# Feeding TensorE a gated hybrid block's weights as whole fp32 on the two column halves, instead of as hi and lo parts

## What was changed

The splitting goes: `w_hi`, `w_lo`, `round_units`, `split_units`, their semaphores and the `PLAIN` list. The freed room goes to the ring: 16 slots of one unit (64 KB in each partition, where `raw`, `w_hi` and `w_lo` had 32 + 16 + 16). SP starts one 0.5 MB transfer for each unit, as soon as TensorE has done with the unit 16 before it. The tile (two units) stays the clock of the steps.

Own and heads products: for each unit the matmul of k = 0 goes to the first 64 PSUM partitions and the one of k = 1 to the last 64, both whole fp32 with a stationary operand of 64 columns. The two halves are summed where hi and lo were. "Two" and "one" units take one whole fp32 matmul where they took three of fp32r. Activations are kept once, as fp32 columns: the DVE instructions that made the lo parts are gone, and ACT and DVE share what ACT made alone for x, mem and pm. The bias matmul reads `bm_raw` directly, with 64 columns.

```diff
-RAW = 4
-SPLIT = 4
+RAW = 16
...
-            def load(t):
-                if t >= RAW:
-                    sp.wait_ge(s_lo, splits(UNITS * (t - RAW + 1)))
-                    for unit in range(UNITS * (t - RAW), UNITS * (t - RAW + 1)):
-                        if plain[unit]:
-                            sp.wait_ge(s_mm, unit + 1)
-                src = stream[t] if t < shared else w_out[t - shared]
-                sp.dma_start(raw[:, t % RAW, :], src).then_inc(s_raw[t % RAW], 16)
+            def load(unit):
+                if unit >= RAW:
+                    sp.wait_ge(s_mm, unit - RAW + 1)
+                src = stream[unit] if unit < shared else w_out[unit - shared]
+                sp.dma_start(raw[:, unit % RAW, :], src).then_inc(s_raw[unit % RAW], 16)
...
+                pe.wait_ge(s_raw[unit % RAW], (unit // RAW + 1) * 16)
+                w = [raw[:, unit % RAW, k * GC:(k + 1) * GC] for k in range(HK)]
+                half = [slice(k * CHUNK, (k + 1) * CHUNK) for k in range(HK)]
+                first, final = i == 0, i == g.units - 1
+                if g.kind == "own":
+                    y = stationary.get(g.name, xs)
+                    for k in range(HK):
+                        last = pe.matmul(acc[half[k], g.banks[0], :], y[:, i * HK + k, :], w[k], start=first,
+                                         stop=final and not (g.gate and k == 0))
+                    if g.gate and final:
+
+                        row = int(g.name[4:]) * 4 + g.j
+                        one = ident[0:KT, row:row + 1].broadcast_to([KT, CHUNK])
+                        last = pe.matmul(acc[half[0], g.banks[0], :], one, bm_raw[:, :], start=False, stop=True)
+                elif g.kind == "heads":
+                    for n, b in enumerate(g.banks):
+                        for k in range(HK):
+                            last = pe.matmul(acc[half[k], b, 0:MHD], pm[:, i * HK + k, 2 * g.j + n, :],
+                                             w[k][:, n * MHD:(n + 1) * MHD], start=first, stop=final)
                 else:
...
+                            last = pe.matmul(acc[:, b, :], a, w[k], start=kt == 0, stop=kt == g.kts - 1)
...
-            def round_units(t):
-                act.wait_ge(s_raw[t % RAW], (t // RAW + 1) * 16)
...
-                    act.activation(w_hi[:, k % SPLIT, :], raw[:, t % RAW, n * UC:(n + 1) * UC], ACT.Copy).then_inc(s_hi, 1)
...
-            def split_units(t):
...
-                    dve.tensor_tensor(w_lo[:, k % SPLIT, :], raw[:, t % RAW, n * UC:(n + 1) * UC],
-                                      w_hi[:, k % SPLIT, :].bitcast(F32), ALU.subtract).then_inc(s_lo, 1)
```

## What the kernel has to compute

```
xn   = rmsnorm(x);  memn = rmsnorm(mem)                    # 256 x 2048 each
parts = split(xn @ w_in)                                   # inputs and gates of four branches, 1024 wide
y_ssm  = glu(gelu(ssm(s_u)))    * silu(s_z)                # complex state space scan, then w_glu
y_conv = conv3(c_c * c_h) * c_b * silu(c_z)
y_att  = sliding_window_attention(a_q, a_k, a_v) * silu(a_z)
y_mem  = cross_attention(m_q, memn @ w_mem_kv)  * silu(m_z)
merged = sum_b sigmoid(xn @ w_merge[b] + b_merge[b]) * (y_b @ w_branch[b])
out = x + merged @ w_out
```

## The kernel as it stood

| | |
|---|---|
| time, median of 3 runs | 800.89 us (798.5 to 801.46) |
| profiled execution, span of its slowest core (first to last instruction) | 799.3 us |
| spans of the 8 cores | 785.3 to 799.3 us |
| TensorE matmul busy, DVE busy, ACT busy, POOL busy | 658.2, 667.7, 524.3, 230.8 us |
| read from HBM by the core | 229.17 MB, 288 GB/s over the span |

### Its profile

How to read it: one execution, slowest core, us unless ns; L and a number is a source line. 1 busy time by engine, 2 the same in 40 slices (tenths; PEclk the granted TensorE clock), 3 DMA queues, 4 the chain that set the end, 5 groups by cost and what they waited for, 6 DMA issues and landing times.

```text
span 799.3 us, 8763 instructions; the slowest of 8 cores (785.3 to 799.3 us)
## 1 busy us (share of the span) xinstructions
PE 658.2 (82%) x2998; PEld 471.6 (59%) x2998; DVE 667.7 (84%) x690; ACT 524.3 (66%) x650; POOL 230.8 (29%) x200
## 2 busy tenths in 40 slices
PE   1578999699998999875898999877685985987886
PEld 1446877587766778763565667644353643654553
DVE  3798889477878888879978867898999699788896
ACT  3886887577677778664677778854253444587764
POOL 4560000003003030319118640498829204000000
PEclk9799999899999999987999999999698998899999
DMA  8999999999999999985798999977388598899995
GB/s 273 321 295 335 326 304 318 294 288 335 301 337 323 291 297 309 305 262 194 212 305 278 338 340 327 328 257 254 135 284 282 163 289 285 260 320 338 326 338 180
DMA packets 33868, 230.79 MB, mean 289 GB/s; under 512 B 3648, under 2 KB 5968, under 8 KB 6176
## 3 DMA queue, kind: packets, MB, share of 16 engines
q1 hardware_dynamic: 31120, 226.77, 86.8%
q10 hardware_dynamic: 2496, 1.86, 1.1%
q0 software_dynamic: 208, 1.60, 0.6%
HBM read 229.17 MB, written 1.05 MB: 288 GB/s over the span
## 4 chain that ended last, share of the span: by engine, by line
PE 27%; DMA 26%; DVE 18%; issue 11%; POOL 9%; ACT 8%; SPq 0%; DVEq 0%; ACTq 0%; POOLq 0%
DMA raw<-in_stream 21%; DVE w_lo L1149 12%; PE acc L612 6%; PE acc L613 5%; ACT w_hi L873 5%; PE acc L637 4%; PE acc L638 3%; PE acc L639 3%; DMA mem_rows<-in_mem 3%; DVE own_w L1406 2%; POOL own_z L1645 2%; PE side L724 2%; DMA raw<-in_w_out 1%; PE acc L609 1%; POOL hist L1604 1%
## 5 line engine op out<-in xcount | busy, mean ns | idle before, releaser
L1149 DVE TENSOR_TENSOR w_lo<-raw,w_hi 128x1024 fp32r<-128x1024 f32 x403 | 523.2, 1341 | 102.3 <-ACT w_hi L873 99.5
L873 ACT ACTIVATE w_hi<-raw 128x1024 fp32r<-128x1024 f32 x403 | 409.6, 1053 | 243.4 <-DMA raw<-in_stream 101.8
L612 PE MATMUL acc<-w_hi,xs 128*128 128x512 f32 x450 | 202.0, 449 | 56.3 <-DVE w_lo L1149 48.4
L613 PE MATMUL acc<-w_lo,xs 128*128 128x512 f32 x450 | 185.0, 411 | 0.0
L612 PEld LDWEIGHTS acc<-w_hi,xs 128*128 128x128 f32 x450 | 89.6, 199 | 105.6 <-DVE w_lo L1149 70.9
L613 PEld LDWEIGHTS acc<-w_lo,xs 128*128 128x128 f32 x450 | 89.9, 200 | 18.9 <-issue 3.1
L637 PE MATMUL acc<-w_hi,x_parts 128*128 128x512 f32 x144 | 60.3, 418 | 18.5 <-DVE w_lo L1149 16.1
L476 POOL TENSOR_SCALAR stat<-stat 128x2 f32<-128x2 f32 (+4 forms) x5 | 2.0, 391 | 248.8 <-ACT junk L991 125.3
L638 PE MATMUL acc<-w_lo,x_parts 128*128 128x512 f32 x144 | 58.4, 406 | 0.0
L639 PE MATMUL acc<-w_hi,x_parts 128*128 128x512 f32 x144 | 58.4, 405 | 0.0
L637 PEld LDWEIGHTS acc<-w_hi,x_parts 128*128 128x128 f32 x144 | 27.9, 194 | 30.9 <-DVE w_lo L1149 19.8
(11 more groups left out here) (333 smaller groups left out, 993.2 us busy)
## 6 DMA issues: line engine op xcount, KB each, us to landing
raw<-in_stream SPq DMA_DIRECT2D x204, 1024.0 KB, 8.1
raw<-in_w_out SPq DMA_DIRECT2D x8, 1024.0 KB, 8.6
x_rows<-in_x SPq DMA_DIRECT2D x2, 1024.0 KB, 8.8
mem_rows<-in_mem SPq DMA_DIRECT2D x1, 2048.0 KB, 27.5
bc<-in_ssm_bc POOLq DMA_DIRECT2D x1, 1536.0 KB, 13.0
line_dram<-line ACTq DMA_DIRECT2D x1, 768.0 KB, 20.3
bias<-line_dram ACTq DMA_DIRECT2D x2, 256.0 KB, 11.5
x_res<-in_x_own ACTq DMA_DIRECT2D x1, 256.0 KB, 8.8
```

The costliest lines, as they stand in the source:

```text
L612: pe.matmul(o, y, hi, start=first, stop=False)
L613: last = pe.matmul(o, y, lo, start=False, stop=final and not g.gate)
L873: act.activation(w_hi[:, k % SPLIT, :], raw[:, t % RAW, n * UC:(n + 1) * UC], ACT.Copy).then_inc(s_hi, 1)
L1149: dve.tensor_tensor(w_lo[:, k % SPLIT, :], raw[:, t % RAW, n * UC:(n + 1) * UC], w_hi[:, k % SPLIT, :].bitcast(F32), ALU.subtract).then_in ...
```

## A guess before measuring

Before, the bound alternated between stream and DVE's splitting; after, TensorE would bound units 24 to 127 and the stream the end. 58.6 + 209 + 131 + 336 + 6.7 = 741 us, predicted 742, range 708 to 790.

## On the chip

Faster: a run takes 8.1% less time than it did.

The changed kernel takes 736.38 us against 799.69 us for the kernel before in the same set. The ratio is 0.9188, with a 95% interval of 0.9121 to 0.9255. The forecast was 742 us. The profiled execution took 735.0 us with a span of 733.2 us. In some executions of every kernel the cores of one die (0 to 3 or 4 to 7) show a lower granted clock and take longer; the ratios leave these out, and for kernels with hardly an execution free of it the spans of the quicker cores are given.

A forecast was written before the change was run, and what follows sets the result against it.

The forecast's parts named there:

- Stretch 1: Start to unit 24, the first "two" unit: paced by landing of x, mem and 25 units, 58.6 us.
- The halves run side by side: Own and heads units: two fp32 matmuls on column halves overlap, 0.9 us per unit; rival in series 1.8, 957 us, chance 0.14.
- the formula: Whole time once TensorE is the bound: 366 + 328 u, u being an own unit's time; slower than before from 1.32 us.
- A record takes 0.45 us: TensorE: one fp32 record of 512 columns takes 0.45 us, two make one fp32 matmul of 0.90.
- stretch 2: Units 24 to 127: TensorE becomes the bound, 209 us against a stream of 165.
- stretch 3: Units 128 to 199: 131 us against a stream of 114; unit 200 starts at 398 us with the ring full.
- 14.4 us at edges: Units 24 to 127: where two own units stand between full-width ones, one more 0.45 us slot, for 32 pairs.
- 64 changes of mode: Units 24 to 127: going between a half and the full array costs about 0.1 us each, 6.4 us.
- the fast rival: TensorE loses nothing at edges and changes, 188 us for units 24 to 127, stream at 337 GB/s: 712 us, chance 0.08.
- stretch 4: Units 200 to 423: the stream is the bound, 110.9 MB at 330 GB/s, 336 us; TensorE needs 276.
- no loss for small transfers: Stream in 0.5 MB transfers: no rate lost; rival of 5% lost, 17 us, 759 us, chance 0.05.
- The scan chain: POOL's scan, step 136 to L828 at step 159: 85 us against 73 of stream; TensorE waits 12 us, covered by the ring.

The follow-up runs named there:

- e2: Kernel after, but the first half of each group's units goes to the lower column half and the rest to the upper: 872.79 us, ratio 1.0898.
- e1: Kernel after, but both k rows of a unit go to one column half, even units left and odd right: 745.79 us, ratio 0.9309.
- e8: Kernel after, with 28 of the 32 u and km units skipping the second operand's product of their second k row: 712.02 us, ratio 0.8892.
- e7: Kernel after, with 1 MB transfers into 8 two-unit slots, each row two 4 KB pieces: 737.55 us, ratio 0.9209.
- e3: Kernel after, with 1 MB transfers into 8 two-unit slots, one 8 KB piece per partition: 727.28 and 728.21 us, ratio 0.9097.
- e9: Kernel after, with ScalarE's pass over the weights put back whole, VectorE's on 512 of 1024 columns, 14 slots: median 767.92 us.
- e5: Kernel after, with ScalarE's and VectorE's passes over the weights put back, results never read, 14 slots: 792.34 us profiled, median 808.62.
- e12: Kernel after, with only the 32 u and km units split again, 1 MB transfers in 8 KB rows, 6 slots: 733.44 us, ratio 0.9105.

## Looking back

### Why the prediction was right, and where it wasn't

- *Stretch 1, 58.6 us, set by what has landed.* 62.2, and by another cause. The prediction let ScalarE wait for mem until near 45 us and said that its next results are first needed near unit 24. TensorE needed one at once. The chain of the kernel after and TensorE in order of time:

```profile
21.02 23.78 DMA mem_rows<-in_mem
51.81 9.98 PE L563 MATMUL acc<-raw,xs 128*64 128x512 f32 x32 [13.13 <-DVE cb L1104]
```

  mem is started behind 16 transfers, at 21.02 us, and lands at 44.8. ScalarE, which works in order, waits for it ahead of the copy (L819) that VectorE needs to empty a bank (L1104), and TensorE stands idle for 13.13 us with weights in the ring. What mem at the head of the queue would give wasn't tried.
- *The halves run side by side.* Right: u came out at 0.93 us (eight records in 1.86 us, from 71.69 to 73.55), as L750 and L828 had suggested. In series it is 1.8 (e2). One kernel lies on each side of the break-even at u = 1.32: the kernel after, and e2, for whose 873 us the formula gives (872.8 - 366) / 328 = 1.55 and whose trace has 1.54 us for an own unit on average.
- *A record takes 0.45 us.* It takes 0.43: in the kernel after (its rows stand beside those of e1) four records take 1.71 us from 74.52 to 76.23. The row that the 0.45 was read from the earlier trace rows ends with a change to another form, L764. That is 8 us of stretch 2 (172 for its products, not 180) and 5 of stretch 3.
- *"Matmuls start in order", so 14.4 us at edges.* Wrong. A unit near the end, which waited for its landing, shows it. Kernel after, TensorE in order of time in windows that end at 725.379, 725.381, 725.84 and 725.90 us (the last figure counts the records started by then):

```profile
725.37 0.61 PE L563 MATMUL acc<-raw,m_t 128*64 128x512 f32 x1 [0.18 <-DMA raw<-in_w_out]
725.37 0.65 PE L563 MATMUL acc<-raw,m_t 128*64 128x512 f32 x2 [0.18 <-DMA raw<-in_w_out]
725.37 1.04 PE L563 MATMUL acc<-raw,m_t 128*64 128x512 f32 x3 [0.18 <-DMA raw<-in_w_out]
725.37 1.08 PE L563 MATMUL acc<-raw,m_t 128*64 128x512 f32 x4 [0.18 <-DMA raw<-in_w_out]
```

  Two records had started by 725.381, and until 725.80 no third: first both halves' first records, then both second ones, though the program issues both records of one half ahead of the other's. e1 shows the same over four records. There is no edge slot. The Trainium skill (TensorE: Matmul & The Clock Gate, Part 3: Packing small matmuls) says that matmuls keep program order in their starts; on two column halves the trace and e1 don't agree.
- *64 changes of mode at 0.1 us, 6.4 us.* Too little. From 71.69 to 77.18 us pass 5.49 us; four records' time on the halves and eight on the full array make 12 x 0.43 = 5.16, which leaves 0.33 for two changes, 0.17 each. With 0.43 for a full record, L750 and L828 leave 0.17 and 0.15 too: the record's wrong size had hidden it. The Trainium skill (TensorEngine Tiling, Key Properties) says that a change of tiling mode drains TensorE, and the trace agrees, with the 0.17 us that the prediction had estimated by it. Stretch 2 is then 172 for the products, about 12 for some 70 changes (side matmuls bring a few more) and 4 for the side matmuls themselves: 188, with no wait left. That the fast rival also had 188 is luck: it had 0.45 for a record and nothing for changes.
- *Stretch 3, 131 us.* 123: 5 us by the record's size, the rest by fewer waits.
- *"Unit 200 starts at 398 us, and the ring is full."* Wrong in both. Unit 200 starts at 373.6. Just before it, four units of az and the 16 of vm pass in 21.4 us (338.38 to 359.74), in which the stream brings 13.6 units; then TensorE waits for a landing:

```profile
359.74 13.97 PE L583 MATMUL acc<-raw,x_cols_own 128*128 128x512 f32 x32 [0.32 <-DMA raw<-in_stream]
```

  From 373.6 to 727.8 us at 333 GB/s 118 MB came in, where 110.9 were left by the sum, so 3 of the 16 slots were full, not 16. That is the 18 us by which stretch 4 came out longer. It pays back most of the 29 us of stretches 2 and 3, and that is luck: the ring is drained by which units stand ahead of unit 200, not by how early it starts, as e8 shows: there it starts 24 us earlier still, and the end comes 23 us earlier. With stretches 2 and 3 as forecast and the ring as found, the same sum gives 58.6 + 209 + 131 + 354 + 6.7 = 759.
- *Rate 330 GB/s, no loss for small transfers.* The rate was 333. "No loss" is wrong by 2.3%, 8 us, and by another cause than weighed: e7 clears the number of transfers, e3 and e7 together show the length of the pieces. The Trainium skill (DMA: Bandwidth & Descriptors, Rules for kernel authors) asks for 1 MiB or more per transfer; e7 does that and gains nothing, so the trace doesn't agree with the size as the cause.
- *The scan chain, 85 us, a wait of 12 at L828.* The chain took 62 us (492.42 to 554.65), and L828's successor, L775, starts only at 565.44, without a wait for it. The durations of the earlier trace rows were those of GpSimd beside VectorE's splitting: in the kernel after the step takes 1.05 us, beside half a pass 1.05 to 1.61 (e9), beside a whole one 1.92 (e5). The Trainium skill (SBUF — State Buffer, Who interferes with whom) has a VectorE instruction with two SBUF inputs contend with a GpSimd one that reads SBUF; the trace agrees.
- *What the splitting costs around the scan.* The forecast counted what the splitting held up only as a stream that would be full without it, and never priced it by itself. e5 does: 57 us by the end.
- *What would show it.* Unit 128 came at 250.7, later than 242 but not near 267. The share between 100 and 390 us was 0.94 and not below 0.9, with single stretches of 50 us down to 0.90, and 1.00 after; ACT and DVE fell by 411 and 518 us, as said.

### To carry over

Ask of every row whose duration goes into the sum what else ran beside it and what it ends with: GpSimd's 1.9 us were 1.05 once VectorE's passes were gone, and TensorE's 0.45 us per record were 0.43 and a change of form. Where a kernel goes from a stretch bound by TensorE to one bound by the stream, count how many slots are full at that point from the units just before it. When transfers are moved ahead of another in a queue, ask what the engine that waits for the later one does next, in its own order. Matmuls on the two column halves need no careful order within a pair of units, only that the units come in pairs. Long pieces (8 KB for each partition) and not large transfers made the stream faster.

### Of the hardware, not expected

- Two matmuls on different column halves both started between 725.36 and 725.381 us, against their order in the program, and whole units of four records run beside each other (e1, e2).
- A change between the column halves and the full array costs some 0.17 us: 0.33 for two, from 71.69 to 77.18 us of the kernel after.
- 0.5 and 1 MB transfers run at the same 333 GB/s with 4 KB pieces; 8 KB pieces gave 341 at the same share of 1.00 in e3, and 335 in e12 on another chip.
- A two-input VectorE pass over 128x1024 makes a GpSimd operation on 128x512 take 1.92 us instead of 1.05, and half a pass up to 1.61.
